# Recurrence of a three-layer stack: its buffers laid over the memory of the matrix operands, and six of its eight head pairs normed, gated and split inside its last stretch

### What is the reference?

```python
    def step(state, inp):
        r_t, w_t, k_t, v_t, kk_t, b_t = inp
        sa = jnp.einsum('bhvk,bhk->bhv', state, -kk_t)
        state = (state * w_t[:, :, None, :] + sa[..., None] * b_t[:, :, None, :]
                 + v_t[..., None] * k_t[:, :, None, :])
        y = jnp.einsum('bhvk,bhk->bhv', state, r_t)
        return state, y
...
    mean = jnp.mean(y, axis=-1, keepdims=True)
    var = jnp.mean(jnp.square(y - mean), axis=-1, keepdims=True)
    y = ((y - mean) * lax.rsqrt(var + LNX_EPS) * lnx_w.astype(f32).reshape(H, N)
         + lnx_b.astype(f32).reshape(H, N))
    bonus = jnp.sum(rh * kh * r_k.astype(f32), axis=-1, keepdims=True) * vh
    out = (y + bonus).reshape(B, L, D).astype(h.dtype) * g
    return out @ w_o
```

### What was edited?

- The recurrence's buffers are now views of the operand buffers, chosen so that tiles 0 to 5 of `Hh` and `Hl` and the cut buffers of the first piece of `rwkv_wo` lie over tiles that are no longer used once the last stage begins. Tiles 6 and 7 lie over tiles that pair 7 still needs.
- The variances go to two PSUM banks, pairs 0 to 5 in one, pairs 6 and 7 in the other, with a root and a reciprocal for each.
- A new part, `norms`, of 15 steps is woven into the last stage: root and reciprocal (in two halves) of the first six pairs, the cut of the first piece of `rwkv_wo`, and for each of the six pairs the spreading matmul, scaling, bonus, gate and split.
- Behind the recurrence only pairs 6 and 7 are left. Their spreading matmuls come after the third strip of the output projection.

```diff
...
-def core_memory(k, ctx):
...
+def core_memory(k):
+
+
+    k.op_ctx.close()
+    with ExitStack() as ctx:
+        hh, hl = (k.sb(f"rw_over_{n}", [P, KT * T], F32, ctx)[:, :] for n in ("h_hi", "h_lo"))
+        wh, wl = ([k.sb(f"rw_over_{n}_{i}", [P, PIECE], F32, ctx)[:, :] for i in range(2)] for n in ("w_hi", "w_lo"))
+    k.open_operands()
...
+    masked = lambda ap: ap[:, 0:3 * T].rearrange("p (n c t) -> p n c t", n=3, c=NB)
+    heads = lambda ap: ap.rearrange("p (c u t) -> p c u t", c=NB, u=2)
+    k.GM = [[masked(hh), masked(hl)], [masked(wh[1]), masked(wl[1])]]
+    k.BK = [hh[:, n * T:(n + 2) * T].rearrange("p (x c t) -> p x c t", x=2, c=NB) for n in (3, 6)]
+    k.XT = [heads(hl[:, n * T:(n + 2) * T]) for n in (3, 6)]
+    k.XC = [k.diag, by_chunk(hh[:, 5 * T:6 * T])]
+    k.XO = heads(hl[:, 5 * T:6 * T])
+    k.IX.append(heads(wh[0][:, 0:2 * T]))
+    k.MX = by_chunk(wh[0][:, 2 * T:2 * T + NB * HD])
+    k.W2.append(wh[0][:, 2 * T + NB * HD:2 * T + NB * HD + D - 2 * P])
+    k.AT.append(wl[0][:, 0:T])
+    k.SQ = wh[1][:, 3 * T:4 * T]
+    small = [wl[1][:, 3 * T + n * P:3 * T + (n + 1) * P] for n in range(4)]
+    k.ST, k.RH, k.SA = small[0:2], small[2], small[3]
+    k.RN2 = k.TWA[0:16, :]
 def mask(k, name):
...
 HEAD, FIRST, INVERT, STATES, REST, GATES = 15, 2, 3 * (LEVELS - SEED) + 2, 3 * NB + 2, 7, 2 * (KT - 1)
-
-def core_order(k, head, first, invert, states, rest, gates):
+EARLY = 6
+NORMS = 2 * EARLY + 3
+
+
+def core_order(k, head, first, invert, states, rest, gates, norms):
...
         parts = [(invert(j), INVERT) if j < KT else (gates(), GATES)]
         if j >= 1:
             parts.append((states(j - 1), STATES))
+        if j == KT:
+            parts.append((norms(), NORMS))
         if j < KT:
             steps = [(rest(j), REST)]
             if j + 2 < KT:
...
 def core_tensor(k):
     pe, s, c = k.pe, k.s, k.c
-    var = take(k, "var", s.rw_root, "var", keep=True)
+    var = {0: take(k, ("var", 0), s.rw_root, ("var", 0), keep=True)}
     def rest(j):
         pe.wait_ge(*s.prep.at(("rt", j)))
...
         pe.matmul(out[:, :], c("blockones"), k.R[:, j, :], start=True, stop=True).then_inc(*s.state_mm.tick(("mean", j)))
         yield
         pe.wait_ge(*s.state_act.at(("square", j)))
-        pe.matmul(var[0:16, :], c("head_col")[:, 16 - 2 * j:32 - 2 * j], k.SQ[:, :], start=(j == 0),
-                  stop=(j == KT - 1)).then_inc(*s.varied.tick(j))
+        b, n = j // EARLY, j % EARLY
+        if b not in var:
+            var[b] = take(k, ("var", b), s.rw_root, ("var", b), keep=True)
+        pe.matmul(var[b][0:16, :], c("head_col")[:, 16 - 2 * n:32 - 2 * n], k.SQ[:, :], start=(n == 0),
+                  stop=j in (EARLY - 1, KT - 1)).then_inc(*s.varied.tick(j))
     def gates():
         for j in range(KT - 1):
...
             yield
             yield
-    core_order(k, head_tensor, first_tensor, invert, states, rest, gates)
+    def norms():
+        k.bank.give(("var", 0))
+        yield
+        yield
+        for j in range(EARLY):
+            norm_tile_tensor(k, j)
+            yield
+            yield
+
+    core_order(k, head_tensor, first_tensor, invert, states, rest, gates, norms)
     gate_tile_tensor(k, KT - 1)
-    k.bank.give("var")
+    k.bank.give(("var", 1))
+
+
+def norm_tile_tensor(k, j):
+
+    b, n = j // EARLY, j % EARLY
+    out = take(k, ("rs", j), k.s.mixed, ("rs", j))
+    k.pe.wait_ge(*k.s.prep.at(("rs", b)))
+    k.pe.matmul(out[:, :], k.c("head_row", 16)[:, n * P:n * P + P], (k.RN, k.RN2)[b][:, :], start=True,
+                stop=True).then_inc(*k.s.prep_mm.tick(("rs", j)))
+
+
+def norm_tile_vector(k, j):
+
+    dve, s, o = k.dve, k.s, k.scratch[j % 6][:, :]
+    dve.wait_ge(*s.prep_mm.at(("rs", j)))
+    dve.scalar_tensor_tensor(out=o, in0=k.R[:, j, :], scalar=k.vec("rwkv_lnx_w", j), in1=k.bank["rs", j][:, :],
+                             op0=ALU.mult, op1=ALU.mult).then_inc(*s.mixed.tick(("rs", j)))
+    yield
+    dve.wait_ge(*s.mixed.at(("rs", j)))
+    dve.wait_ge(*s.prep.at(("bv", j)))
+    dve.scalar_tensor_tensor(out=o, in0=o, scalar=k.vec("rwkv_lnx_b", j), in1=k.K[:, j, :], op0=ALU.add,
+                             op1=ALU.add).then_inc(*s.mixed.tick(("bonus", j)))
+    dve.wait_ge(*s.mixed.at(("bonus", j)))
+    dve.wait_ge(*s.gate.at(j))
+    dve.tensor_tensor(by_chunk(o), by_chunk(o), k.V[:, :, j * P:(j + 1) * P], ALU.mult).then_inc(*s.mixed.tick(("gated", j)))
+    if j % EARLY:
+        lower_tile_vector(k, j - 1)
+    yield
+
+
+def lower_tile_vector(k, j):
+    k.dve.wait_ge(*k.s.h_hi.at(("rwkv_wo", j)))
+    k.dve.tensor_tensor(k.Hl[:, j, :], k.scratch[j % 6][:, :], k.Hh[:, j, :], ALU.subtract).then_inc(*k.s.h_lo.tick(("rwkv_wo", j)))
+
+
+def upper_tile_scalar(k, j):
+    k.act.wait_ge(*k.s.mixed.at(("gated", j)))
+    k.act.activation(k.Hh[:, j, :], k.scratch[j % 6][:, :], ACT.Copy).then_inc(*k.s.h_hi.tick(("rwkv_wo", j)))
+
+
+def root_scalar_of_heads(k, b):
+
+    act, s = k.act, k.s
+    act.wait_ge(*s.varied.at((EARLY - 1, KT - 1)[b]))
+    act.activation((k.RN, k.RN2)[b][:, :], k.bank["var", b][0:16, :], ACT.Sqrt, bias=k.c("eps")[0:16, 1:2],
+                   scale=1.0 / HD).then_inc(*s.rw_root.tick(("var", b)))
 def gate_tile_tensor(k, j):
...
         for _ in range(2 * (KT - 1)):
             yield
-    core_order(k, head_vector, first_vector, invert, states, rest, gates)
-    dve.wait_ge(*s.rw_root.at("var"))
-    dve.reciprocal(k.RN[:, :], k.RN[:, :]).then_inc(*s.prep.tick("rs"))
+    def norms():
+        for half in range(2):
+            w = slice(half * T // 2, (half + 1) * T // 2)
+            dve.wait_ge(*s.rw_root.at(("var", 0)))
+            dve.reciprocal(k.RN[:, w], k.RN[:, w]).then_inc(*s.prep.tick(*([("rs", 0)] if half else [])))
+            yield
+        for j in range(EARLY):
+            yield from norm_tile_vector(k, j)
+        lower_tile_vector(k, EARLY - 1)
+        yield
+
+    core_order(k, head_vector, first_vector, invert, states, rest, gates, norms)
+    dve.wait_ge(*s.rw_root.at(("var", 1)))
+    dve.reciprocal(k.RN2[:, :], k.RN2[:, :]).then_inc(*s.prep.tick(("rs", 1)))
 def core_scalar(k):
...
             yield
             yield
-    core_order(k, head_scalar, first_scalar, invert, states, rest, gates)
-    act.wait_ge(*s.varied.at(KT - 1))
-    act.activation(k.RN[:, :], k.bank["var"][0:16, :], ACT.Sqrt, bias=c("eps")[0:16, 1:2], scale=1.0 / HD).then_inc(*s.rw_root.tick("var"))
+    def norms():
+        root_scalar_of_heads(k, 0)
+        yield
+        cut_hi(k, k.place["act"] + 1)
+        yield
+        for j in range(EARLY):
+            yield
+            upper_tile_scalar(k, j)
+            yield
+
+    core_order(k, head_scalar, first_scalar, invert, states, rest, gates, norms)
+    root_scalar_of_heads(k, 1)
     gate_tile_scalar(k, KT - 1)
...
     for j in range(1, KT):
         invert_blocks(k, j)
         put_odd_rows(j)
+    cut_lo(k, k.place["pool"] + 1)
 def invert_blocks(k, j):
...
 def rwkv_out_tensor(k):
-    pe, s = k.pe, k.s
-    for j in range(KT):
-        out = take(k, ("rs", j), s.mixed, ("rs", j))
-        pe.wait_ge(*s.prep.at("rs"))
-        pe.matmul(out[:, :], k.c("head_row", 16)[:, j * P:j * P + P], k.RN[:, :], start=True,
-                  stop=True).then_inc(*s.prep_mm.tick(("rs", j)))
-    linear_tensor(k, "rwkv_wo", "rwkv_wo", KT, 2, k.Hh, k.Hl, s.h_lo, lambda kt: ("rwkv_wo", kt), lambda o: (s.x, ("rwkv_wo", o)))
+    s = k.s
+
+    def last_tiles(n):
+        if n == 2:
+            for j in range(EARLY, KT):
+                norm_tile_tensor(k, j)
+
+    linear_tensor(k, "rwkv_wo", "rwkv_wo", KT, 2, k.Hh, k.Hl, s.h_lo, lambda kt: ("rwkv_wo", kt), lambda o: (s.x, ("rwkv_wo", o)),
+                  last_tiles)
 def rwkv_out_vector(k):
     dve, s = k.dve, k.s
-
-    def lower(j):
-        dve.wait_ge(*s.h_hi.at(("rwkv_wo", j)))
-        dve.tensor_tensor(k.Hl[:, j, :], k.scratch[j % 6][:, :], k.Hh[:, j, :], ALU.subtract).then_inc(*s.h_lo.tick(("rwkv_wo", j)))
-
-    for j in range(KT):
-        o = k.scratch[j % 6][:, :]
-        dve.wait_ge(*s.prep_mm.at(("rs", j)))
-        dve.scalar_tensor_tensor(out=o, in0=k.R[:, j, :], scalar=k.vec("rwkv_lnx_w", j), in1=k.bank["rs", j][:, :],
-                                 op0=ALU.mult, op1=ALU.mult).then_inc(*s.mixed.tick(("rs", j)))
-        dve.wait_ge(*s.mixed.at(("rs", j)))
-        dve.wait_ge(*s.prep.at(("bv", j)))
-        dve.scalar_tensor_tensor(out=o, in0=o, scalar=k.vec("rwkv_lnx_b", j), in1=k.K[:, j, :], op0=ALU.add,
-                                 op1=ALU.add).then_inc(*s.mixed.tick(("bonus", j)))
-        dve.wait_ge(*s.mixed.at(("bonus", j)))
-        dve.wait_ge(*s.gate.at(j))
-        dve.tensor_tensor(by_chunk(o), by_chunk(o), k.V[:, :, j * P:(j + 1) * P], ALU.mult).then_inc(*s.mixed.tick(("gated", j)))
-        if j:
-            lower(j - 1)
-    lower(KT - 1)
+    for j in range(EARLY, KT):
+        for _ in norm_tile_vector(k, j):
+            pass
+    lower_tile_vector(k, KT - 1)
```

(28 more changed lines are left out.)

### Where does the old version spend its time?

One profiled execution on the slowest core, in us unless ns is written; L12 is line 12 of the kernel. 1 busy time (PEld: TensorE's weight loads), 2 busy tenths in 40 slices (PEclk: granted clock), 3 DMA queues, 4 the chain that ended last, 5 costly groups with the idle time before them and its releaser, 6 DMA issues.

```text
span 2593.7 us, 29954 instructions
## 1 busy us (share of the span) xinstructions
PE 2432.4 (94%) x12020; PEld 1907.8 (74%) x12020; DVE 979.0 (38%) x1649; ACT 853.4 (33%) x1299; POOL 1041.3 (40%) x576
## 2 busy tenths in 40 slices
PE   7988999999898899989999999999989987899998
PEld 5755788887556666657888877888778756788886
DVE  3674430221776666353202132212233553321222
ACT  3345441332333333233313333222233262422222
POOL 5577344343235333123444433444434412244433
PEclk8999999999899899989999999999999988999999
DMA  4210222322311322022223222233223201233321
GB/s 154 66 33 17 82 98 98 98 98 92 136 65 40 96 50 52 15 98 85 95 98 97 97 85 86 98 98 98 87 83 98 82 25 56 82 98 98 98 81 65
DMA packets 168082, 212.37 MB, mean 82 GB/s; under 512 B 30661, under 2 KB 97818, under 8 KB 167610
## 3 DMA queue, kind: packets, MB, share of 16 engines
q1 hardware_dynamic: 166096, 205.91, 25.2%
q10 hardware_dynamic: 1850, 4.55, 0.6%
HBM read 201.26 MB, written 9.97 MB: 81 GB/s over the span
## 4 chain that ended last, share of the span: by engine, by line
PE 81%; DVE 9%; ACT 4%; issue 3%; POOL 2%; DMA 0%; ACTq 0%; DVEq 0%; SPq 0%; POOLq 0%
PE bank L540 23%; PE bank L542 23%; PE bank L541 23%; PE bank L2334 1%; DVE score L938 1%; POOL prob L1060 1%; DVE top L935 1%; PE bank L2463 1%; POOL w_lo L523 1%; PE bank L3043 1%; DVE h_lo L664 1%; DVE ssq L696 1%; ACT w_hi L492 1%; DVE scratch L1836 1%; DVE x_t L1511 1%
## 5 line engine op out<-in xcount | busy, mean ns | idle before, releaser
L523 POOL TENSOR_TENSOR w_lo<-raw,w_hi 128x2048 fp32r<-128x2048 f32 (+2 forms) x174 | 790.2, 4543 | 1278.1 <-ACT w_hi L492 1278.1
L540 PE MATMUL bank<-h_hi,w_lo 128*128 128x512 f32 x1768 | 706.7, 400 | 31.7 <-DVE h_lo L664 15.5
L542 PE MATMUL bank<-h_hi,w_hi 128*128 128x512 f32 x1768 | 694.4, 393 | 0.0
L541 PE MATMUL bank<-h_lo,w_hi 128*128 128x512 f32 x1768 | 694.2, 393 | 0.0
L492 ACT ACTIVATE w_hi<-raw 128x2048 fp32r<-128x2048 f32 (+2 forms) x174 | 327.2, 1882 | 770.8 <-PE bank L542 770.8
L540 PEld LDWEIGHTS bank<-h_hi,w_lo 128*128 128x128 f32 x1768 | 335.6, 190 | 130.5 <-issue 32.2
L541 PEld LDWEIGHTS bank<-h_lo,w_hi 128*128 128x128 f32 x1768 | 335.9, 190 | 72.0 <-issue 3.6
L542 PEld LDWEIGHTS bank<-h_hi,w_hi 128*128 128x128 f32 x1768 | 335.2, 190 | 71.0
L540 PE MATMUL bank<-u_hi,w_lo 128*128 128x512 f32 x512 | 199.2, 389 | 0.0
L541 PE MATMUL bank<-u_lo,w_hi 128*128 128x512 f32 x512 | 199.2, 389 | 0.0
L542 PE MATMUL bank<-u_hi,w_hi 128*128 128x512 f32 x512 | 199.2, 389 | 0.0
(11 more groups left out here) (457 smaller groups left out, 3019.1 us busy)
## 6 DMA issues: line engine op xcount, KB each, us to landing
raw<-in_w_ffn_in SPq DMA_DIRECT2D x88, 512.0 KB, 4.8
raw<-in_mlp_w_up SPq DMA_DIRECT2D x32, 1024.0 KB, 5.3
raw<-in_mlp_w_down SPq DMA_DIRECT2D x32, 1024.0 KB, 5.0
raw<-in_w_ffn_out SPq DMA_DIRECT2D x20, 1024.0 KB, 5.0
raw<-in_rwkv_w_rkv SPq DMA_DIRECT2D x12, 1024.0 KB, 5.0
raw<-in_w_mix_in SPq DMA_DIRECT2D x12, 1024.0 KB, 5.1
raw<-in_dsa_w_in SPq DMA_DIRECT2D x8, 1024.0 KB, 5.3
raw<-in_dsa_w_o SPq DMA_DIRECT2D x8, 512.0 KB, 6.2
```

Source lines behind the costliest of these rows:

```text
L523: pool.tensor_tensor(k.Wl[w][:, 0:n], raw[:, 0:n], k.Wh[w][:, 0:n], ALU.subtract).then_inc(*s.w_lo.tick(i))
L540: pe.matmul(out, wl, xh, start=first, stop=False)
L541: pe.matmul(out, wh, xl, start=False, stop=False)
L542: return pe.matmul(out, wh, xh, start=False, stop=last)
```

### How fast was the old version?

| | |
|---|---|
| time, median of 3 runs | 2590.8 us (2585.74 to 2594.95) |
| time of the profiled execution | 2595.03 us |
| its span | 2593.7 us |
| TensorE matmul busy | 2432.4 us (94%) |
| VectorE / ScalarE / GpSimd busy | 979.0 / 853.4 / 1041.3 us |
| mean granted clock of TensorE | 0.971 of full speed |
| chain that ended last | PE 81%, DVE 9%, ACT 4%, issue 3%, POOL 2% |

### What did the forecast say?

The prediction took TensorE to bound the kernel: 21.6 - 6.4 - 2 - 4 - 2 - 1 = 6 to 7 us gained, so 2584 us, 2574 to 2594 in 8 of 10 cases.

### Did it help?

New time over old: 1.0070, so slower.

The changed kernel takes 2607.3 us (2605.2 to 2614.0) where the kernel before takes 2589.8 us (2585.7 to 2595.0): a ratio of 1.0070, with a 95% interval of 1.0048 to 1.0092. It is slower by 17.5 us, where 6 to 7 us of gain were forecast. The profiled execution took 2607.3 us, its span is 2605.9 us, and TensorE's mean granted clock fell from 0.971 to 0.964.

The account below looks back on a forecast made before the run.

Parts of the forecast that it names:

- The wait for VectorE behind the recurrence, 21.6 us, goes away: Between last gate product and output projection: with six pairs done before, the projection follows directly, removing 21.6 us of VectorE's time.
- Six spreading products cost 1.06 us each at full clock, 6.4 us in all: In the last stage: six spreading matmuls come back as TensorE work, about 1.06 us each at full clock, costing 6.4 us.
- New waits of TensorE in the stage, 4 us: In the last stage: added VectorE and ScalarE work and a GpSimd cut make TensorE wait, costing 4 us.
- Starting the projection at half clock, 2 us: At the start of the output projection: beginning at the halved clock costs 2 us.
- Two spreading products inside the projection, 2 us, and a wait for tile 7, 1 us: Inside the output projection: two more spreading matmuls cost 2 us, and waiting for tile 7 costs 1 us.
- The strongest way to the other side, 2603 us with a falling clock: Last stage: ScalarE waits on VectorE, VectorE on GpSimd; state chain stretches some 20 us, clock falls; about 2603 us; slower 0.10.

### Why was the prediction wrong?

The main cause of the measured 17.5 us is TensorE's clock. The change puts six products of 16 rows by 512 columns into the last stage of the recurrence, and with them the clock is at half through most of the stage, 55.8 us long instead of 26.8 us. Behind the stage, from the mean of pair 7 to the projection, 17.6 us were won (8.62 us instead of 26.27), which doesn't make up for it. Those six products alone, put into the kernel before, made it 31.7 us slower (2623.0 against 2591.3 us) with no new wait of TensorE. The same six given 128 rows, with nothing else changed but where two small tiles lie, turned the changed kernel from 1.0070 of the time before to 0.9960 (2582.4 against 2594.8 us).

- *The wait for VectorE behind the recurrence, 21.6 us, goes away.* Right. The projection follows the last gate product directly (it ended near 1147.7 and the projection starts at 1147.67), where 19 us lay between them before, and its first products no longer wait (2.6 us before).
- *Six spreading products cost 1.06 us each at full clock, 6.4 us in all.* This is the step that failed. It priced them as work of TensorE and took the full clock that the kernel before shows in this stage (23.14 of 25 us busy) for granted; in the changed kernel the stage grew by 29.0 us. TensorE is just as busy there (22.75 of 25 us, then 29.17 of 30) at a clock of 0.58 and 0.56. With the clock kept full, by 128 rows and a later start, the whole stage grew by only 3.7 us, to 30.5 us: the six products filled 1.0 us of waits that were there (idle 0.8 us instead of 1.9), and with 128 rows each gave way to the next matmul after 0.91 to 0.97 us, not 1.05 us.
- *New waits of TensorE in the stage, 4 us.* Too high as time, and wrong in kind. The new one is the 1.18 us on the reciprocal. Its price isn't its length: that wait alone, put into the kernel before, made it 9.5 us slower (2600.8 against 2591.3 us), of which the trace shows 5.9 us in the stage, with about 9 us at half clock behind the wait.
- *Starting the projection at half clock, 2 us.* Its first matmul is at full clock (0.50 us; 0.76 us in the kernel before). The low clock lay ahead of it, in the stage and in the gate product behind it.
- *Two spreading products inside the projection, 2 us, and a wait for tile 7, 1 us.* The first is right: the two took 1.98 us. The second is too high: tile 7's low part is ready at 1163.06, its first matmul starts at 1163.13, and the trace lists no wait of TensorE from 1150 to 1175.
- *The strongest way to the other side, 2603 us with a falling clock.* The time was near and the clock did fall in the stage, but that is luck, since the path to it wasn't the one named: the copies of ScalarE and the operations of VectorE don't hold up the state chain (the longest of these waits is 0.7 us), and GpSimd's cut held no VectorE operation (0.75 us beside it).

Why was it not seen? The rows of the kernel before had the clue: behind the recurrence the eight spreading products took 13.45 us, 1.68 us each, with TensorE busy in 12 of 12 us between 1120 and 1132 and a granted clock of 0.50 to 0.52. The prediction put it down as "at a lower clock" and asked no further. It also showed that TensorE can be busy with 16-row products and not get its clock back.

The account of the two profiled executions: the way from the stage's first gate product to the projection grew from 53.0 to 64.4 us, so 11.4 us (29.0 us more in the stage, 17.6 us less behind it); the projection no longer waits at its start (2.6 us) and has two spreading products inside (2 us). Their spans differ by 12.2 us, and the medians by 17.5. Over the eight traces the stage begins between 1078.6 and 1086.1 us, a spread that is there by an early product of the recurrence (859.7 to 866.6 us) and covers the 5 us between the two.

What stays open: single 16-row products don't always bring the clock down. With the spreading only started later, five of the six still ran at about full clock, with a dip of a few us behind the second (0.57 over 4 us), and that kernel was level with the one before (2593.0 against 2591.3 us). What decides between a dip and a lasting fall isn't shown. Nor is it shown whether the clock answers to the 16 rows themselves or to the later start of the matmul behind them (1.05 us against 0.91). The layout of the buffers over the operands' memory was not tried by itself, but from that early product to the stage all eight traces take 218.7 to 219.6 us, with the old layout (three) or the new (five), so up to the stage it costs nothing.

The Trainium skill, "TensorE: Matmul & The Clock Gate", section "What's actually happening", says that the gate is set by how busy TensorE has been. The runs agree only in part: behind an idle stretch of 1.14 us the clock did go down, but 49.60 busy us of 51 at half clock show that busy time, as the profile counts it, isn't enough to keep it up. The same page of the Trainium skill, section "Why this matters for your kernels", says that a matmul over 32 rows takes the same time as one over 128. The runs agree for 16 rows: 1.12 us with 16 and 1.08 to 1.13 us with 128, both at full clock, so the added rows are free.

### What carries over to other kernels?

Before moving a product with few rows (a spreading matmul, a sum over a few rows) into a stage where TensorE works at full clock, look at what the clock does where such products stand close together in the trace; if it is low there with TensorE busy, price the move at half clock for the whole stage. Such a product can be given all 128 rows, with zeros in the stationary matrix, at no cost in time: here that was worth about 1.1% of the kernel. The moving rows held other finite values; rows of zeros there were not tried. And a short wait of TensorE can cost more than its length: starting the products two steps later, so that other matmuls cover the 1.2 us, gave another 6.7 us (2575.7 against 2582.4 us). The later places also took away a second dip of the clock that wasn't behind a wait, so not all of this is the wait's.

### What did the runs show of the hardware?

- TensorE stayed at 1.2 GHz for more than 50 us while it was busy 97% of the time, with gate products of 128 and 32 rows, state products of 64 and 128 columns, and one 16-row product in every 8 to 10 us (the six products alone in the kernel before). The same stage without the 16-row products ran at 2.4 GHz (26.8 us), and so it did with 128 rows in them and the later start (30.5 us).
- A single idle stretch of 1.14 us ahead of gate products was followed by 9 us at 1.2 GHz (the wait alone in the kernel before).
- Behind an idle stretch of 1.18 us the clock was back within about 4 us where the six products had 128 rows, and after about 37 us where they had 16 (TensorE busy 35.93 of 37 us from 1089 to 1126, at 0.50); there it fell again some us later.
- Behind a product of 16 rows at full clock the next matmul started 1.05 us after it, behind one of 128 rows and the same 512 columns after 0.91 to 0.97 us.
